# Second attention: scores in two banks, and the output projection's first products inside it

**Profiler page.** One profiled execution on the slowest core, in us unless ns is written; L12 is line 12 of the kernel. 1 busy time (PEld: TensorE's weight loads), 2 busy tenths in 40 slices (PEclk: granted clock), 3 DMA queues, 4 the chain that ended last, 5 costly groups with the idle time before them and its releaser, 6 DMA issues.

```text
span 2334.5 us, 30550 instructions
## 1 busy us (share of the span) xinstructions
PE 2238.3 (96%) x10242; PEld 1747.5 (75%) x10242; DVE 1537.7 (66%) x2360; ACT 1196.7 (51%) x1774; POOL 290.9 (12%) x248
## 2 busy tenths in 40 slices
PE   7998999899999999987999999999999989999997
PEld 5776676778888888874766788888777767888885
DVE  7788866899999999976654643333446656333334
ACT  4333435688888888874434333333235654233333
POOL 0000000344433334423000000000020000000000
PEclk9999999999999999999999999999999999999999
DMA  8511246799999999995210132333221112323332
GB/s 333 192 55 63 94 168 228 261 370 389 394 389 389 391 392 392 388 327 165 90 55 20 62 117 90 99 99 105 94 90 55 64 46 71 109 90 99 99 108 81
DMA packets 107473, 415.72 MB, mean 178 GB/s; under 512 B 20161, under 2 KB 32705, under 8 KB 82640
## 3 DMA queue, kind: packets, MB, share of 16 engines
q1 hardware_dynamic: 87408, 378.47, 43.4%
q0 software_dynamic: 19504, 34.73, 6.0%
q10 hardware_dynamic: 432, 0.87, 0.1%
HBM read 408.67 MB, written 43.65 MB: 194 GB/s over the span
## 4 chain that ended last, share of the span: by engine, by line
PE 77%; DVE 9%; issue 5%; ACT 4%; DVEq 2%; DMA 2%; POOLq 0%; SPq 0%; POOL 0%; ACTq 0%
PE PS L298 22%; PE PS L300 22%; PE PS L299 22%; PE PS L718 2%; DVE wl L197 2%; PE PS L2044 2%; ACT wh L192 2%; PE PS L740 2%; PE PS L729 1%; DMA ada_wa<-wada 1%; DVE XTl L2097 1%; PE PS L2069 1%; DVEq L1730 1%; PE PS L1208 1%; DVE S2a L772 1%
## 5 line engine op out<-in xcount | busy, mean ns | idle before, releaser
L197 DVE TENSOR_TENSOR wl<-raw,wh 128x1024 fp32r<-128x1024 f32 x239 | 292.7, 1226 | 357.5 <-ACT wh L192 351.3
L298 PE MATMUL PS<-HTh,wh 128*128 128x512 f32 x1184 | 473.0, 400 | 5.7 <-ACT V L889 2.2
L197 DVE TENSOR_TENSOR wl<-eraw,wh 128x1024 fp32r<-128x1024 f32 x384 | 457.3, 1218 | 17.1 <-ACT wh L192 13.5
L300 PE MATMUL PS<-HTh,wl 128*128 128x512 f32 x1184 | 461.9, 390 | 0.0
L299 PE MATMUL PS<-HTl,wh 128*128 128x512 f32 x1184 | 461.6, 390 | 0.0
L192 ACT ACTIVATE wh<-raw 128x1024 fp32r<-128x1024 f32 x239 | 251.7, 1055 | 299.2 <-PE PS L300 272.8
L192 ACT ACTIVATE wh<-eraw 128x1024 fp32r<-128x1024 f32 x384 | 392.6, 1054 | 18.2 <-PE PS L300 16.1
L298 PEld LDWEIGHTS PS<-HTh,wh 128*128 128x128 f32 x1184 | 222.7, 188 | 67.9 <-issue 13.2
L300 PEld LDWEIGHTS PS<-HTh,wl 128*128 128x128 f32 x1184 | 222.4, 188 | 47.4
L299 PEld LDWEIGHTS PS<-HTl,wh 128*128 128x128 f32 x1184 | 222.8, 188 | 44.9 <-issue 1.4
L298 PE MATMUL PS<-wh,XTh 128*128 128x512 f32 x536 | 221.3, 413 | 2.5 <-DVE wl L2229 2.0
(11 more groups left out here) (419 smaller groups left out, 3536.2 us busy)
## 6 DMA issues: line engine op xcount, KB each, us to landing
eraw<-wstream SPq DMA_DIRECT2D x192, 1024.0 KB, 9.6
raw<-wstream SPq DMA_DIRECT2D x240, 512.0 KB, 3.3
ada_w<-wada SPq DMA_DIRECT2D x20, 512.0 KB, 6.0
eraw<-wexp SPq DMA_DIRECT2D x9, 1024.0 KB, 7.7
ada_wb<-wada SPq DMA_DIRECT2D x2, 2048.0 KB, 15.6
ada_l<-wada SPq DMA_DIRECT2D x8, 512.0 KB, 3.3
ada_g<-wada SPq DMA_DIRECT2D x2, 2048.0 KB, 10.8
expert_sum<-LM SPq DMA_DIRECT2D x8, 512.0 KB, 5.4
```

What stands on the lines that cost most here:

```text
L197: nc.vector.tensor_tensor(wl[:, ci % RING, :], src, wh[:, ci % RING, :].bitcast(F32), ALU.subtract).then_inc(split_done, 1)
L298: nc.tensor.matmul(o, lh, rh, start=start, stop=False)
L300: return nc.tensor.matmul(o, ll, rh, start=False, stop=stop)
```

**Timings so far.**

| what | value |
|---|---|
| time, median of 3 | 2336.77 us (2334.52 to 2337.5) |
| profiled execution | time 2336.59 us, span 2334.5 us |
| TensorE (PE) busy in the span | 2238.3 us, 96% |
| VectorE (DVE) busy | 1537.7 us, 66% |
| ScalarE (ACT) busy | 1196.7 us, 51% |
| one high split (L192, ACT) / one low split (L197, DVE) | 1.05 us / 1.23 us |
| second attention, first scores to last values | about 1197.1 to 1268.2 us |
| TensorE busy from 1215 to 1225 us | 9.32 of 10 us |
| TensorE busy from 1275 to 1285 us (projection) | 10.00 of 10 us |
| granted clock from 1195 to 1205 us, then | 0.83, then 1.00 |

**Computes.**

```python
def block(args):
    i, qn_b, qr_b = args
    logits = (jnp.einsum('bqhd,bkhd->bhqk', qn_b, k_nope) + jnp.einsum('bqhd,bkd->bhqk', qr_b, k_rope))
    logits = jnp.where(_chunk_mask(i * Q_BLOCK, s), logits * scale, NEG_BIG)
    p = jax.nn.softmax(logits, axis=-1)
    return jnp.einsum('bhqk,bkhd->bqhd', p, v)
...
o = _from_blocks(o).reshape(b, s, MLA_HEADS * MLA_V)
mix = o @ w_o
...
h = _layernorm(ALPHA * h + mix, ln_mix_g[i], ln_mix_b[i])
```

**Modification.** The attention keeps the scores of two units instead of four (`depth=2`, banks 2 and 3), which leaves banks 0 and 1 free. The products of tiles 0 and 1 of `mla_out` with heads 0 to 5 are issued inside the attention at steps 12, 14, 20, 22, 28 and 30, ahead of that step's scores, six products each time; `mla_ready` waits for the head pair's outputs. The projection's fourth chunk is split in step 1 of the attention. The projection then sweeps four tiles at once, tiles 2 and 3 in the banks of the scores: heads 0 to 5 of tiles 2 and 3, heads 6 and 7 of tiles 0 and 1, and heads 6 and 7 of tiles 2 and 3. The loop for four tiles, which existed, becomes a function of its own.

```diff
+        def four_products(pe, c0, u0, rhs, k_ready, order, spare_free=None):
+
+            for t, c in order:
+                b = (u0 + c) % 2 + c // 2 * 2
+                if c == 0:
+                    k_ready(pe, t)
+                if t == 0:
+                    pe.wait_ge(split_done, c0 + c + 1)
+                    if c < 2:
+                        pe.wait_ge(bank_free[b], (u0 + c) // 2 + 1)
+                    elif spare_free:
+                        pe.wait_ge(*spare_free)
+                rh, rl = rhs(t)
+                r = slice(t * P, t * P + P)
+                ci = c0 + c
+                mm = three_pass(PS[:, b, :], wh[:, ci % RING, r], wl[:, ci % RING, r], rh, rl, t == 0, t == DT - 1)
+                if t == DT - 1:
+                    mm.then_inc(chunk_used, 1)
...
             unit_at2 = unit_at[0]
             assert unit_at2 % 2 == 0
+            mo0, mo_unit = CHUNK_AT["mla_out"], unit_at[0]
+            MLA_AT = {12: (0,), 14: (1,), 20: (2,), 22: (3,), 28: (4,), 30: (5,)}
+            MLA_LAST = ([(k, c) for k in range(6) for c in (2, 3)] + [(k, c) for k in (6, 7) for c in (0, 1)]
+                        + [(k, c) for c in (2, 3) for k in (6, 7)])
+
+            def mla_ready(pe, k):
+
+                pe.wait_ge(heads2[0], heads2[1] - 32 + 8 * (k // 2) + 8)
+
+            def mla_pe(pe, s_):
+                if s_ in MLA_AT:
+                    four_products(pe, mo0, mo_unit, ht, mla_ready, [(k, c) for k in MLA_AT[s_] for c in (0, 1)])
+
+            def mla_act(act, s_):
+                if s_ == 1:
+                    split_act(act, mo0 + AHEAD)
+
+            def mla_dve(dve, s_):
+                if s_ == 1:
+                    split_dve(dve, mo0 + AHEAD)
+
             heads2 = attention("a2", 8, 1, P,
...
-                      lambda dve, h, j, w, m: CM[:, S - w:S], MLA_SCALE, Eb, Ptb, S2b, pairs=True, depth=4, ready_pe=a2_ready)
+                      lambda dve, h, j, w, m: CM[:, S - w:S], MLA_SCALE, Eb, Ptb, S2b, pairs=True, depth=2, base=2,
+                      ready_pe=a2_ready, fill_pe=mla_pe, fill_act=mla_act, fill_dve=mla_dve)
+            masked2 = counted["att_masked"]
...
-            linear("mla_out", tiles_of(8, 8, 8), 1, 8, ht, *evac, ready=heads2, **hooks)
+            linear("mla_out", tiles_of(8, 8, 8), 1, 8, ht, *evac, k_ready=mla_ready, four=True, four_order=MLA_LAST,
+                   spare_free=(sem("att_masked"), masked2), already=1, **hooks)
```

More of the change, by code:

```diff
@@ L304, in build @@
                       + [(t, c) for c in range(4) for t in (DT - 2, DT - 1)])
+        def four_products(pe, c0, u0, rhs, k_ready, order, spare_free=None):
[15 more added lines that the diff above has]
+                    mm.then_inc(chunk_used, 1)
         def linear(name, pattern, loops, units, rhs, evac_act, evac_dve, act_incs=None, before=(), extra_dve=None,
                    ready=None, chunk0=None, rhs_u=None, extra_pe=None, extra_act=None, k_ready=None, late_pe=None,
-                   already=0, first_dve=None, four=False):
+                   already=0, first_dve=None, four=False, four_order=FOUR_ORDER, spare_free=None):
             c0 = CHUNK_AT[name] if chunk0 is None else chunk0
@@ L400, in first_four @@
                 def first_four():
[L402 to L415, removed]
+                    four_products(pe, c0, u0, rhs, k_ready, four_order, spare_free)
                     if extra_pe:
```

**Forecast.** The prediction took TensorE as busy most of the second attention, idling in every pair step for VectorE's reduction and normalisation. Its terms, 3 + 1.6 + 1.5 - 0.6 = 5.5 us, gave 2342.2 us, range 2338 to 2347.

**Effect.** The kernel needs nearly the same time, 0.50% more.

| | kernel before | changed kernel |
|---|---|---|
| time, median | 2335.68 us (6 runs, 2334.52 to 2337.5) | 2347.63 us (6 runs, 2346.01 to 2350.99) |
| ratio | | 1.0050, 95% interval 1.0039 to 1.0060 |
| profiled execution: time, span | 2336.59 us, 2334.5 us | 2346.95 us, 2344.2 us |

The account below looks back on a forecast made before the run.

Parts of the forecast that it names:

- The products, ahead of the scores, fill no idle time: Second attention: 36 products ahead of the scores leave TensorE's idle time unfilled and enter at full price, 8.3 us.
- Two score banks cost nothing in the steady state: Second attention: the second reduction ends at 1219.89 us, before the next scores are loaded at 1220.03 us.
- The extra split at step 1 costs 3 us: Attention start: scores of units 2 and 3 wait for unit 1's reduction behind the split; 3 us, more if clock rises later.
- Three waits for heads' low halves, 1.6 us: At three head pairs, the last low half is written about half a microsecond after TensorE could begin the products; 1.6 us.
- The sweep makes the norm's first mean wait, about 1.5 us: After the attention: four tiles finish within 3.4 us; the mean waits for two splits and two evacuations on VectorE, about 1.5 us.
- The last head's copies, 0.6 us saved: Behind the attention: the projection no longer waits for the last head's two copies, 0.6 us saved.
- The way to the other side: Attention: waits after scores shrink about 1 us at six places, start costs only 2 us; near 2334 us; faster 0.07.
- the sum of 5.5 us: Whole change: split 3, low halves 1.6 and norm's mean 1.5, less 0.6 for the last head's copies.

Follow-up runs that it names:

- the first group of experiments: The first four follow-ups: two banks alone, split moved to step 6, products one step later, tiles one by one; the kernel before, beside them, took 2336.29 us (23 runs).

**Why the prediction had the direction right and the size wrong.**

The prediction said 2342.2 us, at most 2347; measured were 2347.63 us. The products inside the attention gain nothing, as it said, and they carry three costs beside them; two of these were sized too small. **The main cause: the change moves 8.3 us of products to places where TensorE does not wait, so it gains nothing for them, and it adds 5.9 us at the attention's start, 3.9 us of waits in the layer norm and 1.8 us for heads' low halves, with 0.65 us saved behind the last head: 11.0 us between the first scores and the end of the norm's sums.** With four things moved (the split to step 6, the products one step later, the four tiles finished one after another, the norm's mean back behind the third tile) and the same products still inside the attention, the kernel took 2331.8 us, ratio 0.9977 to the kernel before. Below, "the start" is the stretch from the first scores to the end of the scores of step 6.

- *The products, ahead of the scores, fill no idle time.* Right. VectorE's normalisation, for which TensorE idles, stands in VectorE's order behind the reduction of scores that have yet to be computed, so work placed ahead of the scores only delays both. With the products one step later, behind the scores, the rest of the attention took 59.14 us instead of 67.56 us (57.51 us before), and the kernel 2339.09 us.
- *Two score banks cost nothing in the steady state.* Right. With two banks alone TensorE waited for a bank once, 0.69 us, at the second pair. That kernel's median was 2.2 us above the one before, more than this wait; at the start of the attention some executions may keep the lower clock for longer, but the one that was profiled did not, so this stays open.
- *The extra split at step 1 costs 3 us, more if the clock rises later for it.* This step failed by size. The wait itself was 3.42 us, close to the estimate. But the clock was back at 1.00 only about 14 us after the first scores instead of 4, and the start took 5.93 us more, so some 2.5 us came from the clock: TensorE was busy 14.92 us with the same 47 matmuls that took 12.19 us before. The prediction named it and put no number on it. With the split moved to step 6 the wait was 0.69 us and the start 3.0 us shorter, which shows the split's share; it is nearly all waiting. About 2.2 us of lower clock remained there, so this part is not shown to be the split's. What sets the length of that stretch is not settled. The clock was back at 1.00 about 10.5 us after the first scores in both profiles with the wait of 0.69 us and the products, and about 13 to 14 us after them in all four with the wait of 3.42 us; it did not fall at all in the one with two banks alone, which has the short wait too. In two of the four with the long wait the first scores still ran at 1.00 and the clock fell only during that wait.
- *Three waits for heads' low halves, 1.6 us.* Right: 1.77 us, of which 0.9 us is idle time and the rest a slower first product behind each wait (0.50 instead of 0.23 us). They went when the products stood one step later.
- *The sweep makes the norm's first mean wait, about 1.5 us.* Right for that wait, 1.41 us; the step failed in ending there. It counted how soon four tiles end and not what the mean starts: a chain of work on VectorE and ScalarE, at whose end TensorE needs the last sum. The sweep also puts the mean behind the fourth tile instead of the third, so four tiles and not five, 5.45 us each, run over that chain. It took 24.88 us, the four tiles do not cover it, and TensorE waited another 2.63 us (0.16 before). With the tiles finished one by one, but the mean still behind the fourth, the second wait remained at 2.19 us and the kernel took 2348.68 us. With the mean behind the third tile as well it fell to 0.16 us, and the kernel took 2342.27 us. In the three other profiles with a second wait of 2.2 to 2.6 us the clock fell to 0.50 behind it, and from the last sum's start to the end of the norm's sums it took 6.7 us instead of 5.3 us; in the changed kernel's own profile it did not. So the 11.0 us are without this, and the median, 12 us, may hold some of it; that is not shown.
- *The last head's copies, 0.6 us saved.* Right: 0.65 us.
- *The way to the other side, that the products let ScalarE and VectorE run ahead.* It did not occur where the products stood. TensorE's waits for the normalisation were 4.2 us, against 4.3 us before.

So the sum of 5.5 us missed 2.5 us of clock at the start and 2.5 us of the norm's second wait, and with them it would have been 10.5 us.

**What to carry to other kernels.**

Work that is meant to fill a wait pays when it is issued between the instruction that starts the other engine's chain and the one that waits for its end; here 8.3 us of products cost 1.6 us there and 10.05 us one step earlier. When tiles are swept together, follow what the first finished tiles release: a sum that is issued one tile later has one tile less to hide behind (here a wait of 2.63 instead of 0.16 us). And an instruction put into an in-order engine at the start of a pipeline stands in front of everything that waits for that engine: here a split of 1.05 and 1.23 us made TensorE wait 3.42 us for a bank, and in a later step 0.69 us, as long as with no split there at all.

**What the runs showed of the hardware that was not expected.**

The length of the stretch at the lower clock differs much at the same place: TensorE idles 2.15 us before the first scores in each profile, and then the granted clock stayed at 1.00 throughout with two banks alone, was back at 1.00 about 4 us after the first scores in the kernel before, and about 14 us after them in the changed kernel. The start of the attention up to the scores of step 6 took 12.70 us with no such stretch and a wait of 0.69 us, and 16.47 us with one of about 10 us and the same wait. The wait ahead of the norm's last sum shows the same: behind 2.63 us the clock stayed at 1.00 in the changed kernel, and behind 2.62 us it fell to 0.50 in the kernel with the split moved, where the two products of that sum took 2.08 us instead of 1.12. The Trainium skill ("TensorE: Matmul & The Clock Gate", Part 1) says that the same kernel spends a different time at the lower clock from run to run; no run here shows one kernel's trace twice, so the profiles agree with it but do not prove it. Of each execution only the mean clock is on record: for the kernel before it lay between 0.983 (2341.92 us) and 0.993 (2331.42 us) in the first group of experiments.
